# Rotary scores as 64-row tile pairs, with key and query copies moved to ACT and a later weight load

**Profile.** The page is one execution under the profiler, slowest core; times in us unless marked ns, Lnnn a source line. Parts: engine busy times, 40 slices in busy tenths (PEclk is TensorE's granted clock), DMA queues, the critical chain, the costliest instruction groups (busy, mean ns, idle before and its releaser), DMA issues.

```text
span 3219.3 us, 61465 instructions; the slowest of 8 cores (3212.6 to 3219.3 us)
## 1 busy us (share of the span) xinstructions
PE 3116.9 (97%) x25001; PEld 1929.2 (60%) x25408; DVE 1162.3 (36%) x2230; ACT 1028.9 (32%) x1227; POOL 153.3 (5%) x292
## 2 busy tenths in 40 slices
PE   5999999999999999999999999999999999999998
PEld 3555577777777777777785545444444444444444
DVE  5444454444444444444442003316133111111114
ACT  3565444444444444444452112111110000000012
POOL 1000000000000000000001110000000000000010
PEclk8999999999999999999999999999999999999999
DMA  9645300000000000000046785255443444444485
GB/s 161 100 86 99 70 8 15 15 15 15 15 15 8 8 8 8 8 8 8 2 104 107 134 148 98 46 86 95 76 79 66 79 76 75 79 73 78 79 165 169
DMA packets 49811, 208.08 MB, mean 65 GB/s; under 512 B 5888, under 2 KB 6016, under 8 KB 46336
## 3 DMA queue, kind: packets, MB, share of 16 engines
q0 software_dynamic: 41472, 174.15, 31.6%
q1 hardware_dynamic: 8064, 29.99, 2.9%
HBM read 369.85 MB, written 8.39 MB: 117 GB/s over the span
## 4 chain that ended last, share of the span: by engine, by line
PE 90%; DVE 4%; issue 3%; ACT 2%; DMA 2%; POOL 0%; DVEq 0%; SPq 0%; ACTq 0%; POOLq 0%
PE ps L312 24%; PE ps L1368 10%; PE ps L830 8%; PE ps L788 7%; PE ps L794 7%; PE ps L764 7%; PE ps L744 7%; PE ps L1245 3%; PE ps L517 3%; PE ps L1420 3%; PE ps L1152 2%; PE ps L715 1%; DMA AR<-xaT 1%; PE ps L1125 1%; PE ps L1049 1%
## 5 line engine op out<-in xcount | busy, mean ns | idle before, releaser
L806 ACT ACTIVATE AR<-ps 128x768 bf16<-128x768 f32 (+1 forms) x656 | 603.0, 919 | 669.2 <-PE ps L794 596.3
L312 PE MATMUL ps<-AR 128*128 128x512 bf16 x3502 | 780.7, 379 | 4.7 <-issue 0.4
L312 PEld LDWEIGHTS ps<-AR 128*128 128x128 bf16 x3584 | 350.4, 98 | 418.8 <-issue 2.2
L830 PE MATMUL ps<-AR 128*128 128x129 bf16 x4608 | 373.4, 221 | 7.9 <-DVE AR L769 5.2
L788 PE MATMUL ps<-AR 128*128 128x256 bf16 (+2 forms) x2176 | 358.7, 279 | 1.8 <-DVE AR L730 0.9
L794 PE MATMUL ps<-AR 128*128 128x256 bf16 (+2 forms) x2176 | 358.5, 279 | 0.0
L830 PEld LDWEIGHTS ps<-AR 128*128 128x128 bf16 x4608 | 303.7, 98 | 73.4 <-issue 10.3
L1368 PE MATMUL ps<-AR 128*128 128x512 bf16 x1506 | 340.0, 381 | 1.7 <-issue 0.2
L764 PE MATMUL ps<-AR 128*128 128x128 bf16 x4096 | 290.2, 220 | 4.4 <-DVE AR L585 3.7
L764 PEld LDWEIGHTS ps<-AR 128*128 128x128 bf16 x4096 | 260.0, 98 | 56.7 <-issue 6.7
L517 PE MATMUL ps<-AR 128*128 128x512 bf16 x964 | 262.4, 397 | 19.1 <-DVE AR L439 13.5
(11 more groups left out here) (155 smaller groups left out, 2291.7 us busy)
## 6 DMA issues: line engine op xcount, KB each, us to landing
AR<-wts POOLq DMA_DIRECT2D x256, 512.0 KB, 5.1
AR<-xaT POOLq DMA_DIRECT2D x14, 2048.0 KB, 16.1
AR<-xoT SPq DMA_DIRECT2D x16, 512.0 KB, 4.6
AR<-xo SPq DMA_DIRECT2D x8, 1024.0 KB, 9.3
y<-AR SPq DMA_DIRECT2D x16, 512.0 KB, 4.8
AR<-xaT POOLq DMA_DIRECT2D x8, 512.0 KB, 31.6
AR<-rows SPq DMA_DIRECT2D x12, 256.0 KB, 6.2
AR<-wcA POOLq DMA_DIRECT2D x4, 576.0 KB, 18.0
```

The source lines that it names most:

```text
L312: ins = h.matmul(ps[:, out_pair_b + half, :], w3[:, k, :], act3(k)[:, half * 512:(half + 1) * 512], start=(k == 0), stop=(k == 15))
L806: sc.add("act", lambda h: h.activation(out=pT[pt][:, :, 0:w], in_=ps[:, sb:sb + 2, 0:w], func=AF.Exp), reads=pregs(sb), writes=(("pT", pt),))
L830: ins = h.matmul(ps[:, ob, o:o + 129], pT[pt][:, r, i * n + (j - s["jl"]) * 128:i * n + (j - s["jl"] + 1) * 128], vaug[:, kb, :], start=(k ...
```

**Old kernel.**

- time, median of 3: 3221.74 us
- the profiled execution: 3221.04 us, span of its slowest core 3219.3 us
- PE busy: 3116.9 us, 97% of the span
- DVE busy: 1162.3 us, 36%
- ACT busy: 1028.9 us, 32%
- chain that ended last: PE 90%, DVE 4%, issue 3%, ACT 2%, DMA 2%
- line 794, rotary products, in that chain: 7%

**Reference program.**

```python
def latent_attention(c_q, c_kv, k_rope, cos, sin, q_norm_g, w_uq, kv_norm_g, w_ukv):
    q = (rmsnorm(c_q, q_norm_g) @ w_uq).reshape(B, S, MLA_HEADS, QK_DIM)     # QK_DIM = 128 + 64
    q_nope, q_pe = jnp.split(q, [QK_NOPE], axis=-1)
    q_pe = apply_rope(q_pe, cos[:, :, None, :], sin[:, :, None, :])
    q = jnp.concatenate([q_nope, q_pe], axis=-1)
    kv = (rmsnorm(c_kv, kv_norm_g) @ w_ukv).reshape(B, S, MLA_HEADS, QK_NOPE + V_DIM)
    k_nope, v = jnp.split(kv, [QK_NOPE], axis=-1)
    k_pe = apply_rope(k_rope, cos, sin)                       # (B, S, 64) shared by heads
    ...
    k = jnp.concatenate([k_nope, k_pe], axis=-1)
    # per block of 128 queries:
        s = jnp.einsum('bhqd,bhkd->bhqk', qi, kh).astype(jnp.float32) * scale
        s = jnp.where(mask[None, None], s, -1e30)
        p = jax.nn.softmax(s, axis=-1).astype(vh.dtype)
        return jnp.einsum('bhqk,bhkd->bhqd', p, vh)
```

**Modification.** The load of the query latent weights is issued behind the third tile's, in four quarters, and the quarters are scaled where the third tile first uses them. The rotary query part is summed before the product (one ACT copy and four DVE operations in place of one), and its 64 rows are written to both halves of the partitions. The rotary products then have 64 rows: key block r of a pair of blocks uses partitions 64r to 64r+63. Steps are taken in pairs: first the rotary products of both steps, then the plain products of each. The plain query copy and the copies of key tiles 0 to 5 are made by ACT in place of DVE. The staging of the residual for a later stage has one early load less (7 in place of 8).

```diff
-    place("wcQ", 98, 16)
+    for q in range(4):
+        place(("wcQ", q), 98 + 4 * q, 4)
...
     load_xa(1, 4)
-    sc.dma("pool", lambda h, sem: h.dma_start(out=wcq[:, :, :], in_=wcQ_d[:, :, :]).then_inc(sem, 16), "wcQ", 1, writes=("wcQ",))
...
                 for slot, is_q in accs:
+                    if is_q and u == NQ_:
+                        for q in range(4):
+                            scale_w(range(4 * q, 4 * q + 4), wcq, ("wcQ", q))
...
-                        sc.add("dve", lambda h: h.tensor_scalar(out=qn[hd % 2][:, hs], in0=ps[:, b, :], scalar1=QSC, scalar2=None, op0=ALU.mult),
+                        sc.add("act", lambda h: h.activation(out=qn[hd % 2][:, hs], in_=ps[:, b, :], func=AF.Copy, scale=QSC),
                                reads=pregs(b, 1), writes=(("qn", hd % 2, hs.start),))
...
     def emit_qr(hd, hs, b):
-        sc.add("dve", lambda h: h.scalar_tensor_tensor(out=qr[hd % 2][:, hs], in0=ps[:, b, :], scalar=QSC, in1=Tq[:, hs], op0=ALU.mult, op1=ALU.mult),
-               reads=pregs(b, 1) + ("Tq0", "Tq1"), writes=(("qr", hd % 2, hs.start),))
+        o = qr[hd % 2]
+        n = hs.start
+        sc.add("act", lambda h: h.activation(out=rt0, in_=ps[:, b, :], func=AF.Copy, scale=QSC), reads=pregs(b, 1), writes=("rt0",))
+        sc.add("dve", lambda h: h.tensor_tensor(out=rt1[0:64, :], in0=rt0[64:128, :], in1=Tq[64:128, hs], op=ALU.mult), reads=("rt0", "Tq1"), writes=("rt1",))
+        sc.add("dve", lambda h: h.tensor_tensor(out=rt0[0:64, :], in0=rt0[0:64, :], in1=Tq[0:64, hs], op=ALU.mult), reads=("rt0", "Tq0"), writes=("rt0",))
+        for p0 in (0, 64):
+            sc.add("dve", lambda h, p0=p0: h.tensor_tensor(out=o[p0:p0 + 64, hs], in0=rt0[0:64, :], in1=rt1[0:64, :], op=ALU.add),
+                   reads=("rt0", "rt1"), writes=(("qr", hd % 2, n),))
...
-                sc.add("dve", lambda h: h.tensor_copy(out=kT[:, t * 512:(t + 1) * 512], in_=ps[:, b, :]), reads=pregs(b, 1), writes=(("kT", t),))
+                if t < 6:
+                    sc.add("act", lambda h: h.activation(out=kT[:, t * 512:(t + 1) * 512], in_=ps[:, b, :], func=AF.Copy), reads=pregs(b, 1), writes=(("kT", t),))
+                else:
+                    sc.add("dve", lambda h: h.tensor_copy(out=kT[:, t * 512:(t + 1) * 512], in_=ps[:, b, :]), reads=pregs(b, 1), writes=(("kT", t),))
...
+    def emit_qk2(pair_):
+        for s in pair_:
+            s["sb"] = 2 * rot("sb", 2)
+
+        def fn(h):
+            for s in pair_:
+                sb, n, c0, c1 = s["sb"], s["n"], s["jl"] * 128, (s["jb"] + 1) * 128
+                r_ = qr[s["hd"] % 2]
+                for i, ke in enumerate(s["kes"]):
+                    for r in range(2):
+                        kb = ke + r
+                        h.matmul(ps[:, sb + r, i * n:(i + 1) * n], kpe2[r * 64:r * 64 + 64, kb * 128:(kb + 1) * 128],
+                                 r_[r * 64:r * 64 + 64, c0:c1], start=(i == 0), stop=False, skip_group_check=True)
+            return nope(h, pair_[0])
+
+        def nope(h, s):
...
+                for i, ke in enumerate(s["kes"]):
+                    for r in range(2):
+                        kb = ke + r
+                        ins = h.matmul(ps[:, sb + r, i * n:(i + 1) * n], kT[:, kb * 128:(kb + 1) * 128], q_[:, c0:c1],
+                                       start=False, stop=True, skip_group_check=True)
+            return ins
...
+        sc.add("pe", fn, reads=tuple(rd), writes=tuple(q for s in pair_ for q in pregs(s["sb"])))
+        emit_exp(pair_[0])
+        sc.add("pe", lambda h: nope(h, pair_[1]), reads=tuple(rd), writes=pregs(pair_[1]["sb"]))
+        emit_exp(pair_[1])
...
         if u + 2 < 16:
             load_xa(u + 2, 1)
-        if u == 1:
-            scale_w(range(16), wcq, "wcQ")
+        if u == 0:
+            for q in range(4):
+                sc.dma("pool", lambda h, sem, q=q: h.dma_start(out=wcq[:, 4 * q:4 * q + 4, :], in_=wcQ_d[:, 4 * q:4 * q + 4, :]).then_inc(sem, 16),
+                       "wcQ%d" % q, 1, writes=(("wcQ", q),))
...
-    NEARLY = 8
+    NEARLY = 7
...
+    pairs = [(all_steps[q], all_steps[q + 1]) for q in range(0, len(all_steps), 2)]
+    emit_qk2(pairs[0])
+    for pi_, pr in enumerate(pairs):
+        if pi_ + 1 < len(pairs):
+            emit_qk2(pairs[pi_ + 1])
+        for s in pr:
+            emit_min(s)
+        for s in pr:
...
+            ob = emit_pv(s)
```

More of the change, by code:

```diff
@@ L520, in mm @@
                 return ins
-            sc.add("pe", mm, reads=(("xa", xb_, q), "wcQ" if is_q else ("wcA", q)), writes=pregs(bank, 1) + (() if is_q else pregs(kr, 1)))
+            sc.add("pe", mm, reads=(("xa", xb_, q), ("wcQ" if is_q else "wcA", q)), writes=pregs(bank, 1) + (() if is_q else pregs(kr, 1)))
         def lat_out(slot, bank):
@@ L540, in tile_main @@
             for b in range(4):
-                if b > 0:
-                    sc.add("act", lambda h, b=b: h.activation(out=sq[:, 4 * b:4 * b + 4, :], in_=xt[:, 4 * b:4 * b + 4, :], func=AF.Square),
-                           reads=(("xa", xb_, b),), writes=(("sq", b),))
+                for q in ((1,), (2,), (3,), ())[b]:
+                    sc.add("act", lambda h, q=q: h.activation(out=sq[:, 4 * q:4 * q + 4, :], in_=xt[:, 4 * q:4 * q + 4, :], func=AF.Square),
+                           reads=(("xa", xb_, q),), writes=(("sq", q),))
                 accs = [(b, 0)] + ([(4, 1)] if own and b == (3 if u == NQ_ else 0) else [])
                 for slot, is_q in accs:
+                    if is_q and u == NQ_:
+                        for q in range(4):
+                            scale_w(range(4 * q, 4 * q + 4), wcq, ("wcQ", q))
                     bank = rot("mb", 4)
@@ L799, in emit_qk @@
                writes=pregs(sb))
+    def emit_qk2(pair_):
[12 more added lines that the diff above has]
+        def nope(h, s):
+            ins = None
+            if True:
+                sb, n, c0, c1 = s["sb"], s["n"], s["jl"] * 128, (s["jb"] + 1) * 128
+                q_ = qn[s["hd"] % 2]
+                for i, ke in enumerate(s["kes"]):
[4 more added lines that the diff above has]
+            return ins
+        rd = {}
+        for s in pair_:
+            for ke in s["kes"]:
+                rd[("kT", ke // 4)] = rd[("kpe2", ke // 4)] = None
+            for o in (0, 512):
+                rd[("qn", s["hd"] % 2, o)] = rd[("qr", s["hd"] % 2, o)] = None
+        sc.add("pe", fn, reads=tuple(rd), writes=tuple(q for s in pair_ for q in pregs(s["sb"])))
+        emit_exp(pair_[0])
+        sc.add("pe", lambda h: nope(h, pair_[1]), reads=tuple(rd), writes=pregs(pair_[1]["sb"]))
+        emit_exp(pair_[1])
     def emit_exp(s):
@@ L905, in build @@
     HT = tuple(("hT", k) for k in range(16))
-    STG_KB = [32 + 4 * i for i in range(8)] + [137, 141]
+    STG_KB = [32 + 4 * i for i in range(8)] + [137, 28]
     stg = [v2(kb, 1024, F32) for kb in STG_KB]
@@ L911, in load_stg @@
     def load_stg(k):
-        i = 8 + k % 2 if k < 8 else k - 8
+        i = (8 if k < 7 else 9) if k < 8 else k - 8
         sc.dma("sp", lambda h, sem: h.dma_start(out=stg[i], in_=xoT_d[:, k * 1024:(k + 1) * 1024]).then_inc(sem, 16), "stg%d" % i, 1, writes=(("stg", i),))
     def scale_stg(k):
-        i = 8 + k % 2 if k < 8 else k - 8
+        i = (8 if k < 7 else 9) if k < 8 else k - 8
         sc.add("dve", lambda h: h.scalar_tensor_tensor(out=hT(k), in0=stg[i], scalar=small[:, SM_GPRE + k:SM_GPRE + k + 1],
                                                      in1=rstd_o, op0=ALU.mult, op1=ALU.mult), reads=(("stg", i), "rstd_o", "small"), writes=(("hT", k),))
-    NEARLY = 8
+    NEARLY = 7
     MSC = float(512.0 ** -0.5)
@@ L982, in build @@
     pend = {}
[L984 to L1029, removed]
@@ new lines, in build @@
+    pairs = [(all_steps[q], all_steps[q + 1]) for q in range(0, len(all_steps), 2)]
[6 more added lines that the diff above has]
+        for s in pr:
+            i, hd = s["i"], s["hd"]
+            if i == n_ab and hd + 1 < NHEAD:
+                whn, wrn = head_weights()
+                fill = mixed(hd + 1, whn, wrn)
+                done, span_, base = 0, n_c, n_ab
+            elif i == 0:
+                if hd > 0:
+                    fill = []
+                    for t in range(6, 16):
+                        fill += tile_units(t, whn, wrn)
+                done, span_, base = 0, n_ab - 1, 0
+            if hd == NHEAD - 1:
+                if i == 0:
+                    wsz.prefetch(2)
+                if i == n_ab:
+                    for k in range(NEARLY, 16):
+                        load_stg(k)
+                    wsz.prefetch(NEARLY - 2)
+                    sc.dma("pool", lambda h, sem: h.dma_start(out=v2(189, 4096), in_=memT[:, :]).then_inc(sem, 16), "memn", 1, writes=("memn",))
+                if i >= n_ab + 5 and i - n_ab - 5 < 16 - NEARLY:
+                    scale_stg(NEARLY + i - n_ab - 5)
+            if hd == 0 and i >= 4 and i < 12:
+                sl = slice((i - 4) * 128, (i - 3) * 128)
```

(21 more changed lines are left out.)

**Forecast.** TensorE was taken to set the head loop's time, with room on ACT and DVE. Overlap 121 less 52 for shape changes, less 5 for incomplete pairs, plus 3 at the start: 67 us less, 3155 us, range 3095 to 3230.

**Effect.** Change in run time: -1.3%.

The kernel takes 3184.15 us (median) against 3223.2 us before: ratio 0.9871, 95% interval 0.9844 to 0.9898, so 1.3% faster. The profiled execution took 3184.7 us, its slowest core 3183.2 us.

A forecast was written before the change was run, and what follows sets the result against it.

The forecast's parts named there:

- The overlap: Head loop: two 64-row rotary products with different keys use both array halves; fully simultaneous, 115 to 127 us go, counted 121.
- The 5 us taken off for pairs that run less than fully together: Head loop: 5 us deducted from the gain because some pairs, shortest ones first, overlap less than fully.
- The price of a change: Head loop: 656 tile-shape changes cost 105 us if each waits the full 0.16 us; half was taken, 52 us.
- TensorE waits little on either, so I count nothing: Head loop: key and query copies on ACT and four DVE rotary operations per half fit; counted as no cost.
- The start: First tiles of the latent stage: tile data waits add up to 5.6 us, of which 3 us were counted as gain.

**Why the prediction was right, and where its terms were not.**

The forecast was 67 us less, 3155 us, in a range of 3095 to 3230. It came out 38 us less, 3184 us: the direction and the range held, and of the three outcomes "within 2%" came (chance 0.38), not "faster by over 2%" (0.50). The cause of the gain is two things of about equal size: the head loop became 21.0 us shorter, from 1271.2 to 1250.2 us, because two 64-row products run side by side and save more than the changes of shape and new waits cost, and it starts 18.9 us earlier, 12.1 of them because the third tile's load no longer stands behind the query weights'. The forecast had 64 for the one and 3 for the other. That the sum stayed in the range is in part luck: the start gave 16 us more than counted, the head loop 43 less.

**The overlap was right and a little better than counted.** The claim was that two 64-row rotary products run at the same time in the two halves of the array and win 115 to 127 us, counted as 121. Eight of 256 columns take 0.54 us in the chain in place of 0.88. Four take 0.33 us where the shape is changed for every step, so four more add 0.21, about half of the 0.44 that four took with full rows. With full rows in the changed kernel eight rotary products took 0.87 us for 2,048 columns, so all 589,824 columns 251 us (an estimate), and half of that is 125 us. The 5 us taken off for pairs that run less than fully together do not show in these numbers. The Trainium skill, page "TensorE: Matmul & The Clock Gate", section "Part 3: Packing small matmuls — row/col tiling", gives the span of a pack as one matmul and about 4 ns for each further tile; the 0.21 us for two more packs of two agree, though they are too coarse to show the 4 ns.

**The price of a change was mis-sized: 0.08 us taken, 0.10 to 0.11 measured.** It was guessed as half of the 0.16 us that a product spends passing through. With a change in and out for every step instead of every two, four rotary products of 256 columns took 0.33 us, not 0.22, and the four plain ones behind them 0.54, not 0.44. So 656 changes are 69 us (at 0.105), not 52, and take more than half of the overlap. The time of a whole run agrees: with the 64-row form alone undone the head loop was 55.3 us longer, and 125 less 69 is 56. At one step for each change nothing is left: 0.87 us for rotary and plain together, the same as with 128 rows. The Trainium skill, page "TensorEngine Tiling (Array Packing)", section "Tiling Modes", says that a change of tiling mode drains TensorE; the trace shows a cost at each change, and that it is less than the 0.16 us of the whole passage.

**The term that failed was "TensorE waits little on either, so I count nothing", said of the copies moved to ACT and the longer rotary sum on DVE.** It was read from the waits of the kernel before, in a stretch (0 to 440 us) that holds only the first 20 us of the head loop, and the change does not keep that kernel's order of work. With full rows, but the steps taken in pairs and the copies as in the change, the head loop was 1305.5 us against 1271.2 before: 34 us, and none of it comes from the products, which cost what they cost before. Pairs alone made 9.6 us of it, the copies on ACT with the four-operation rotary 0.1 us, and the remaining 25 arise only together. The waits name 22.6 us for copies by ACT, in the changed kernel and in the one with full rows alike, and none where pairs or copies stand alone. The trace shows how one of them comes about: two steps' exponentials for 1,024 columns, 1.02 us each, run one behind the other on ACT from 1004.8 to 1006.7 us, the copy that frees a PSUM bank stands behind both, and TensorE's next query product, which needs the bank, starts at 1007.55. In the new order of work the fill products of two steps are no longer spaced by score products. That this makes the 25 us is read from these waits; no run isolates it. With the copies still on ACT, but each step's rotary products directly before its plain ones, none of these waits was left; TensorE took longer there too, so that run does not show which of the two helped. DVE is no full way out: with the copies there the head loop was 8.7 us shorter and the kernel 5.4 us faster, since key copies then stood behind the rotary sum, 10.6 us of waits. Which share is due to the place of the copies and which to the longer rotary sum was not separated further than that.

So the head loop adds up: -125 for the overlap, +69 for the changes, +34 for pairs and copies, -22 in all, against -21.0 measured.

**The start was mis-sized because a row was read by its label.** The forecast took the waits labelled as tile data, 5.6 us, and counted 3. A larger wait there was 15.0 us and labelled as DVE's scaling of the query weights. With the weights loaded early but scaled late, TensorE still waited 11.5 us in front of the third tile, now labelled as the tile's load, and the kernel was 12.8 us slower than the changed one: the 2,048 KB of query weights stood ahead of the tile in the same queue, about 12 us at the 167 GB/s of that stretch. The trace of the kernel before had shown it in another row: ACT waited 11.2 us for the load of that tile, until 74.6 us, and TensorE went on at 75.2. Of the 18.9 us this order of loads makes 12.1. The other 6.8 was not tried alone: the later scaling falls in it, and a part of the change that the cuts of the diff leave out, squares that ACT makes one block earlier in these tiles. Kernels with the same start began their head loop at 397.9 to 404.6 us, so some of it may be the spread from run to run.

**What to carry to other kernels.**

A product with half the rows is worth doubling up only if enough columns stand between two changes of shape: here 1,024 full-row columns for a change in and out won nothing, 2,048 won 0.24 us. When work is batched to save such changes, look at what used to stand between the batched pieces: buffers and in-order queues that fitted the old spacing may not fit the new. And before a wait that is put down to an engine is left out of a sum, look at what the other engines wait for at that moment, and at the bytes in the DMA queue.

**What the runs showed of the hardware.**

A change between 128-row and 64-row products costs 0.10 to 0.11 us each way, less than the 0.16 us of a product's passage (220 ns in the records, less the 0.056 us at which products of 128 columns follow each other). Side by side, two 64-row products take the time of one: four more of 256 columns add 0.21 us, where four with full rows take 0.44.

In the start, the long wait for the third tile looks as if it cost the clock as well. Busy us and granted clock in 60:80, before and then after (engine columns as in the order PE, PEld, DVE, ACT, POOL; then clock, DMA share, GB/s):

```profile
60.00:80.00 20.00, 4.95 (x32) 2.46 (x31) 11.71 (x32) 4.18 (x8) 0.00 (x0) 0.57 1.03 170
```

```profile
60.00:80.00 20.00, 17.91 (x166) 9.92 (x166) 10.24 (x23) 13.93 (x22) 0.37 (x1) 0.91 1.04 172
```

But the 0.57 is a mean over a stretch in which TensorE did nothing for 15 us. What counts is the clock that its products got, and the chain shows it by their time, before and then after:

```profile
77.38 0.43 PE ps L517
...
79.08 0.22 PE ps L517
```

```profile
64.68 0.43 PE ps L517
...
67.22 0.22 PE ps L517
```

Before, TensorE came back from the wait at a granted clock of 0.50, the 1.2 GHz level, and its 512-column products took 0.42 to 0.43 us until 78.8 us, then 0.21 to 0.23 at 2.4 GHz. The kernel after has such products as well, from 63.7 to 66.5 us, though TensorE had waited only 2.0 us there, and its granted clock was 0.50 in 64:66. So at this place the lower clock cost both kernels about the same, and it is no part of the difference between them.
